# Where row pairs of a gathered expert layer are worked off: earlier selections for tile 0, more pairs among the branch products, fewer in the spread of gates

### Which function is being tuned?

```python
merged = gates[:, :, 0] * y_a + gates[:, :, 1] * y_b + gates[:, :, 2] * y_c
h = layer_norm(ALPHA * h + merged @ w_o, ln_g, ln_b)
...
v1, i1 = lax.top_k(s1, PEER_TOPK)
v2, i2 = lax.top_k(s2, PEER_TOPK)
cand = (v1[..., :, None] + v2[..., None, :]).reshape(n_tok, PEER_HEADS, PEER_TOPK * PEER_TOPK)
sc, ic = lax.top_k(cand, PEER_TOPK)
...
act = jax.nn.gelu(jnp.einsum('tkd,td->tk', u_tab[ec], xc), approximate=False)
y = jnp.einsum('tk,tkd->td', gc * act, v_tab[ec])
```

### What does the change do?

Tile 0's queries and scores follow after 2 units of the branch products of tiles 1 to 3 instead of 8. VectorE does the first four selections (two steps of two heads) right behind tile 0's norm, not among the branch products, and the row pairs begin with the first branch unit. 52 row pairs instead of 40 stand among the branch products, 42 instead of 44 among the dense selections, 4 instead of 14 in the spread of gates, and of the table sums 92 instead of 100 in the first half; the rest, 67 instead of 59, comes in the second. The later selections are tied to other pairs.

```diff
-YO_PAIRS, TAIL_PAIRS = 40, 50
-TOP_PAIRS = 44
+YO_PAIRS, TAIL_PAIRS = 52, 62
+TOP_PAIRS = 42
...
-X_PAIRS = (14, 0)
-V_PAIRS = (100, PAIRS_IN - TAIL_PAIRS - NORM_PAIRS - TOP_PAIRS - REST_PAIRS - sum(X_PAIRS) - 100)
+X_PAIRS = (4, 0)
+V_PAIRS = (92, PAIRS_IN - TAIL_PAIRS - NORM_PAIRS - TOP_PAIRS - REST_PAIRS - sum(X_PAIRS) - 92)
...
-FIRST_TOPS = 6
-TOP_PAIR = {6: 2, 51: 4, 74: 6, 122: 8, 134: 10, 166: 12, 198: 14}
+FIRST_STEPS = 4
+TOP_PAIR = {40: 4, 80: 6, 108: 8, 134: 10, 166: 12, 198: 14}
 YO_UNITS = 24
-DOTS_UNTIL = 13
+DOTS_UNTIL = 7
...
-EARLY_NEXT = 8
+EARLY_NEXT = 2
...
         if n < DOTS_UNTIL:
-            return max(0, LAG * (n - FIRST_TOPS) // (DOTS_UNTIL - FIRST_TOPS))
-        return min(YO_PAIRS, LAG + (YO_PAIRS - LAG) * (n - DOTS_UNTIL) // (YO_UNITS - 2 - DOTS_UNTIL))
+            return LAG * (n + 1) // DOTS_UNTIL
+        return min(YO_PAIRS, LAG + (YO_PAIRS - LAG) * (n + 1 - DOTS_UNTIL) // (YO_UNITS - 2 - DOTS_UNTIL))
...
                 elif key[1] == 1:
-                    if n == FIRST_TOPS:
-                        for s in range(2):
+                    if n == 1:
+                        for s in range(FIRST_STEPS):
                             gates_of(s)
-                    if n >= FIRST_TOPS + 2:
+                    if n >= 3:
                         after_pairs(tail_pairs(n - 3), tail_pairs(n - 2))
...
             first_norm(0)
+            for s in range(0, FIRST_STEPS, STEP_PAIR):
+                top_halves(s)
+                top_pairs(s)
             for n, key in enumerate([key for key in dve_tail if key[1] == 1]):
                 tail_unit(key)
-                if n == FIRST_TOPS - 2:
-                    top_halves(0)
-                if n == FIRST_TOPS:
-                    top_pairs(0)
                 pairs(tail_pairs(n - 1) if n else 0, tail_pairs(n))
```

### What does the profiler show before the change?

One profiled execution on the slowest core, in us unless ns is written; L12 is line 12 of the kernel. 1 busy time (PEld: TensorE's weight loads), 2 busy tenths in 40 slices (PEclk: granted clock), 3 DMA queues, 4 the chain that ended last, 5 costly groups with the idle time before them and its releaser, 6 DMA issues.

```text
span 1716.4 us, 18701 instructions
## 1 busy us (share of the span) xinstructions
PE 1638.7 (95%) x6876; PEld 1154.5 (67%) x6876; DVE 1134.7 (66%) x2464; ACT 221.7 (13%) x486; POOL 606.7 (35%) x536
## 2 busy tenths in 40 slices
PE   8999999989999889999999888999999999999997
PEld 7788877986655575788887666666666666444443
DVE  4442157130277789999976998888676686755655
ACT  2201024101121102211111221110010010000000
POOL 2000000000047663544562322575554545544330
PEclk9999999999999999999999999999999999999999
DMA  8514200673379997998997778999999999999993
GB/s 308 193 56 150 95 19 1 236 253 129 115 276 395 412 358 257 340 383 331 387 388 268 215 215 284 407 409 409 410 410 410 410 406 410 410 409 409 401 399 124
DMA packets 153670, 510.53 MB, mean 297 GB/s; under 512 B 14519, under 2 KB 41144, under 8 KB 144964
## 3 DMA queue, kind: packets, MB, share of 16 engines
q0 software_dynamic: 74672, 271.55, 41.0%
q1 hardware_dynamic: 78908, 237.79, 37.3%
HBM read 497.71 MB, written 16.29 MB: 299 GB/s over the span
## 4 chain that ended last, share of the span: by engine, by line
PE 85%; DMA 7%; DVE 6%; issue 1%; ACT 1%; SPq 0%; ACTq 0%
PE ps L728 84%; DMA arena<-in_u_cols_dram 4%; DVE arena L1574 1%; DMA arena<-in_w_mem_kv_dram 1%; PE ps L740 1%; DVE arena L1578 1%; DVE arena L1655 1%; DMA arena<-in_w_in_dram 1%; DVE hotg L1578 1%; DVE arena L1589 1%; DMA arena<-in_v_tab_dram 1%; DVE arena L1266 0%; DVE arena L1263 0%; ACT arena L1029 0%; DVE hT_low L1315 0%
## 5 line engine op out<-in xcount | busy, mean ns | idle before, releaser
L728 PE MATMUL ps<-arena 128*128 128x256 f32 (+6 forms) x5752 | 1453.1, 414 | 43.8 <-issue 10.6
L728 PEld LDWEIGHTS ps<-arena 128*128 128x128 f32 (+2 forms) x5752 | 995.4, 188 | 489.9 <-issue 284.1
L690 POOL DMA_INDIRECT arena<-in_u_tab_dram,experts x256 | 306.2, 1196 | 700.6 <-DVE dots L1589 359.6
L1615 DVE SCALAR_TENSOR_TENSOR arena<-arena,coef 128x1024 f32<-128x1024 f32 x240 | 309.2, 1288 | 115.1 <-DMA arena<-in_v_tab_dram,experts 114.3
L1589 DVE CUSTOM_DVE_ANT_0 arena<-arena 128x1024 f32<-128x1024 f32 x256 | 312.8, 1224 | 103.8 <-DMA arena<-in_u_tab_dram,experts 103.4
L702 POOL DMA_INDIRECT arena<-in_v_tab_dram,experts x256 | 290.1, 1133 | 190.1 <-DVE arena L1615 131.1
L1029 ACT ACTIVATE arena<-ps 128x256 f32<-128x256 f32 (+2 forms) x204 | 85.0, 420 | 670.7 <-PE ps L728 637.0
L1029 ACT ACTIVATE arena<-ps,bT 128x128 f32<-128x128 f32 (+2 forms) x68 | 36.4, 537 | 303.1 <-PE ps L728 303.0
L728 PE MATMUL ps<-hT_low,w_high 128*128 128x512 f32 x160 | 62.7, 392 | 1.1 <-DVE hT_low L1315 1.1
L1433 DVE TENSOR_TENSOR arena<-arena,ps 128x128 f32<-128x128 f32 (+1 forms) x32 | 13.3, 416 | 76.2 <-PE ps L728 64.8
L728 PE MATMUL ps<-hT_high,w_low 128*128 128x512 f32 x160 | 62.3, 389 | 0.0
(11 more groups left out here) (136 smaller groups left out, 699.3 us busy)
## 6 DMA issues: line engine op xcount, KB each, us to landing
arena<-in_u_cols_dram SPq DMA_DIRECT2D x128, 512.0 KB, 6.8
arena<-in_v_tab_dram SPq DMA_DIRECT2D x128, 512.0 KB, 6.8
arena<-in_w_in_dram SPq DMA_DIRECT2D x37, 1024.0 KB, 5.5
arena<-in_w_o_dram SPq DMA_DIRECT2D x8, 1024.0 KB, 7.8
arena<-in_w_pq_dram SPq DMA_DIRECT2D x8, 1024.0 KB, 5.5
gates_kept<-arena SPq DMA_DIRECT2D x16, 512.0 KB, 3.8
arena<-gates_kept SPq DMA_DIRECT2D x8, 1024.0 KB, 10.2
beta_copies<-beta_rows SPq DMA_DIRECT2D x1, 4608.0 KB
```

The lines of the kernel that those rows point to most:

```text
L690: nc.gpsimd.indirect_dma_start(out=u_ring[:, n % ROWS, :], out_offset=None, in_=u_tab[0], in_offset=bass.IndirectOffsetOnAxis(ap=experts[: ...
L728: return nc.tensor.matmul(dst, lhsT, rhs, start=start, stop=stop, skip_group_check=True)
L1615: nc.vector.scalar_tensor_tensor(out=y_acc, in0=row, scalar=by, in1=y_acc, op0=ALU.mult, op1=ALU.add).then_inc(v_used, 1)
```

### How fast was the old version?

| | |
|---|---|
| time, median of 3 runs | 1724.05 us (1723.29 to 1727.91) |
| profiled execution, its own time | 1718.19 us |
| its span in the trace | 1716.4 us |
| TensorE (PE) busy | 1638.7 us, 95% |
| VectorE (DVE) busy | 1134.7 us, 66% |
| ScalarE (ACT) busy | 221.7 us, 13% |
| GpSimd (POOL) busy | 606.7 us, 35% |
| moved by DMA | 510.53 MB, mean 297 GB/s |
| chain that ended last | PE 85%, DMA 7%, DVE 6% |

### Did it help?

Faster: a run takes 0.77% less time than it did.

| | before | changed |
|---|---|---|
| time, median of 7 runs | 1724.05 us (1720.79 to 1728.58) | 1711.24 us (1709.26 to 1715.85) |
| profiled execution: own time, span | 1718.19 us, 1716.4 us | 1711.24 us, 1709.4 us |

The ratio of changed to before is 0.9923, 95% interval 0.9902 to 0.9944: 12.8 us less by the medians. The two profiled executions lie only 7.0 us apart, since the one of before is faster than any of its timed runs. So the comparison goes by stretches, cut at four points of TensorE's timeline: the first gate product of tiles 1 to 3, the first product with `w_o` behind their branches, the first one-hot product of the spread, and the first table sum.

The account below looks back on a forecast made before the run. The bound differs by stage: VectorE paces the spread of gates, while TensorE is never idle until the end of the branch products. Sum: 1724 - 12.5 (spread) - 2.5 (branch products) = 1709 us, range 1701 to 1719.

Parts of the forecast that it names:

- The spread: Spread of gates, paced by VectorE: ten of fourteen row pairs leave, about 1.3 us each, 12 to 13 us off the path.
- The branch products: Tiles 1 to 3: twelve more pairs fit through an earlier start; TensorE's 7.4 us wait shrinks by a few us.
- strongest way to the other side: Branch products: transfers do not fit, VectorE falls 20 us behind, TensorE waits for the last branch sum; 1731 us; slower 0.07.
- The table sums: Stage behind the spread: keeps 159 pairs and its TensorE time; only the split of its halves moves.
- The norm hidden under two gate products: Norm before tile 0's scores: its 4.8 us stay hidden under two gate products of 5.1 us.

### Why was the prediction right, and where a step of it failed?

The prediction was 1709 us with a range of 1701 to 1719, and the kernel took 1711.24, down from 1724.05. **The main cause is the spread of gates: with 4 row pairs in it instead of 14 it takes 106.4 us instead of 117.7. The second is the earlier start of the row pairs, which shortens the branch products from 206.8 to 200.1 us. Row pairs that end too late give 5.3 us back.** Together that is -12.7 us in the traces; the medians differ by 12.8.

- **The spread: 12 to 13 us predicted, 11.3 measured.** The step said that VectorE paces it and that a pair costs about 1.3 us, the length of a dot and of the read of the accumulator. With ten pairs put back into it (in the kernel with 100 pairs in the first half of the table sums), the stretch went from 106.4 to 117.2 us and the time rose by 9.7 us. VectorE's busy time in it rose by 11.7 us, not 13, because the records of its instructions overlap a little. With the ten dots kept and their sums on TensorE cut to 8 columns the stretch was 114.6 us, with VectorE busy for 109.3 of them. So 3.5 to 8.2 of the 10.8 us are the dots' and the rest the sums' (TensorE's clock fell in that run, which leaves this width): VectorE paces the stretch, but not alone. VectorE also waits for TensorE's products there, 12.2 us before; that wait is 12.1 us with four pairs too, so the ten pairs did not make it, and 9.0 us with the cut sums.
- **The branch products: 2.5 us predicted, 6.7 measured.** The step said that 79 rows and the weights fit between 425 and 592 us and that TensorE's wait of 7.4 us for the last branch sum would shrink by a few us. The first row was asked for at 420.82 us, the pairs fitted, and the wait fell to 1.3 us. Without the earlier selections the same counts cost 1763.2 us, with TensorE waiting 39.5 us for the last branch sum: the early start is what lets the pairs leave the spread. The prediction's strongest way to the other side (the transfers do not fit, VectorE falls 20 us behind and TensorE waits, 1731 us) was therefore a real danger, but of a kernel without that start. Its reason is only half of what that kernel shows: a selection of 11 us fell into the end of the stage, and in the last 31 us VectorE was busy for 30.6, with the transfers at 281 GB/s.
- **The table sums: no change predicted, +5.3 us measured.** This step failed. It read that 159 pairs stay and only the split moves, and took the split for a formality. But VectorE takes pairs and gate returns in one order, and the load of the last gates waits for TensorE's place in the stage: it is issued 419.0 us after the first table sum, whether 84, 92 or 100 pairs stand ahead of it. With 92 VectorE waited 41.6 us for the returns, then took 218.5 us for the 67 pairs left, and came to the first dense sums 652.8 us after the first table sum, at 1691.15 us. TensorE's last product had ended at 1687.4 us, 17.1 us earlier than before, and only 7.0 us of that reached the end of the span. With 100 pairs ahead the wait was 3.8 us, VectorE was there early, waited 11.9 us for TensorE and took the first dense sums at 646.3 us, and the time was 1704.57 us; with 84 it was 1735.9 us. The loss is smaller than the late arrival, since denser transfers hold TensorE up (with 100 ahead its table sums take 653.8 instead of 649.0 us).
- **The norm hidden under two gate products: right.** In the changed kernel the transposes of tile 0 start at 400.05 us straight behind the two gate products, with no wait.

So the total was right by errors that nearly cancel: the branch products gave 4.2 us more than said and the spread 1.2 us less, and the table sums cost 5.3 us that were not in the sum.

What stays open: how the spread's 10.8 us divide between dots and sums, within the bounds above; and how much of the 39.5 us of the kernel without the earlier selections is the late start and how much the one selection that fell into the end of the stage, for no run separates the two.

### What carries over to other kernels?

When work moves between stages, count what stands behind the last wait that another engine times, not only the total: here the total of 159 pairs stayed, but each pair moved behind the last gate return put off VectorE's end by about 3 us (25.1 us for eight, from 67 to 75), and somewhere between 59 and 67 of them the gathers and not the products began to end the kernel. Moving work into a full stage needs room on every engine that does it, here made by an earlier start; the counts alone made the kernel 37 us slower than it had been. And compare stretches between fixed points rather than spans: single executions of one kernel here lie up to 8 us apart.

### What did the runs show of the hardware that was not expected?

- Behind the last gate return the pairs took 3.25 to 3.35 us each on average, whether 59, 67 or 75 of them were left (the last 25 have only the sum), while VectorE's own work for a whole pair is about 2.6 us (1.22 + 0.08 + 1.28): the transfers set it, at 410 GB/s in the changed kernel from 1496 to 1667 us. The Trainium skill, in "DMA: Bandwidth & Descriptors", section "Specifications", gives a fabric ceiling of 435 GB/s and about 358 GB/s as the HBM limit of one core. This trace, with one core at work, stays below that ceiling and lies above that limit; the measurement decides.
- The last load of gates, 1 MB by SyncE, took 10.1 us from issue to landing with 100 pairs ahead, where the DMA engines moved 413 GB/s in those ten us, and 5.7 us with 92 ahead, where VectorE waited, GpSimd asked for no rows from 1440 to 1463 us and the DMA engines moved 315 GB/s (1457 to 1463 us). The Trainium skill, in "DMA: Bandwidth & Descriptors", section "Issuing engines are not separate DMA queues", says that transfers started by different engines interleave on the same 16 DMA engines. The runs agree: rows gathered by GpSimd and loads by SyncE trade time.
- TensorE's product of 8 columns in f32 took 230 ns by its record where 512 columns take about 597 ns. Records overlap; by busy time it is 3.2 us for 20 of the one and 17.0 us for 37 of the other, 0.16 against 0.46 us: a sixty-fourth of the columns for 35% of the time.
- In the run with cut sums TensorE's granted clock averaged 0.83 over 20 us of the spread (between 1.2 and 2.4 GHz), and one batch's one-hot products took 3.53 us instead of 2.06; in the 20 us from 977 to 997 us TensorE had been busy for 11.3 us, and from 997 to 1007 us for 9.3. In the changed kernel, busy for 81.4 of 106.4 us there, the clock stayed at 1.00.
